# A decoder trunk's expert loop and closing sums: order of copies, products and normalisation changed

### Which function is being tuned?

```python
weights of the six experts: w = w / jnp.sum(w, axis=-1, keepdims=True) * ROUTED_SCALE
...
    def block(inp):
        xb, gb = inp
        a = jnp.einsum('td,edf->tef', xb, w_gate)
        u = jnp.einsum('td,edf->tef', xb, w_up)
        return jnp.einsum('tef,efd->td', jax.nn.silu(a) * u * gb[..., None], w_down)
    ...
    shared = (jax.nn.silu(t @ s_gate) * (t @ s_up)) @ s_down
    return (routed + shared).reshape(b, s, d)
...
        x = x + g2 * _moe(h, ...)
    return _rms(x, norm_final)
```

### Which lines change?

Seven edits go together. In the loop VectorE makes the second remainder before it gates the wide rows. After the loop it gates the first wide half ahead of the multiplication of the shared expert's weights, and the second half behind it. The last narrow activation is turned between the two halves of the last down product, and the last narrow product goes to bank 7 without a wait. The shared expert's products for block 3 move from ahead of the first sum to between the sums of blocks 1 and 2. In the last block TensorE sums two rows and not three, and VectorE four. Block 2 is normalised by VectorE in one instruction after the last block's additions, no longer by ScalarE and GpSimd.

```diff
@@ -330,7 +330,8 @@
         w_raw = [pieces(ringf, w_at[b]) for b in range(2)]
         w_shd = w_raw[0][0].rearrange("p (m n) -> p m n", m=2)
         diag = w_raw[0][1].rearrange("p (i k t) -> p i k t", i=TT, t=P)
-        SUMMED = (3, 3, 3, 3)
+        LAST_NARROW = 7
+        SUMMED = (3, 3, 3, 2)
         w_hi, w_lo = pieces(arenap, 0), pieces(arenap, 6144)
         re.at = 12288
         nfin = re.take(D)
@@ -834,7 +835,7 @@
             pool.wait_ge(sem("xg_loaded1"), 16 * more + 32)
             pool.wait_ge(sem("xg_loaded0"), 16 * more + 32)
             pool.wait_ge(sem("extra_loaded"), 128)
-            for i in range(TT - 1):
+            for i in range(TT - 2):
                 pool.wait_ge(sem("xn_ready"), TT + i + 1)
                 g.tensor_tensor(x[:, i, :], x[:, i, :], nfin, ALU.mult).then_inc(sem("out_ready"), 1)
 
@@ -1381,19 +1382,20 @@
                 pe.wait_ge(sem("acte_ready"), 2 * i + 2)
                 nc.tensor.transpose(bank[6][:, 0:P], acte[1][:, 0:P], ident[:, :]).then_inc(sem("acte_turned"), 1)
 
-            def down_narrow(i):
+            def down_narrow(i, out=4):
 
                 w = w_raw[1][2].rearrange("p (m n) -> p m n", m=2)
                 pe.wait_ge(sem("ae_hi_ready"), 2 * i + 2)
                 pe.wait_ge(sem("w_loaded12"), 16 * i + 16)
-                pe.wait_ge(sem("y_read"), 4 * i + 4)
+                if out == 4:
+                    pe.wait_ge(sem("y_read"), 4 * i + 4)
                 for m in range(2):
                     for n in range(2):
-                        ins = mm(bank[4][NARROW * n:NARROW * n + NARROW, :], ae[:, m, :], w[:, m, 512 * n:512 * n + 512],
+                        ins = mm(bank[out][NARROW * n:NARROW * n + NARROW, :], ae[:, m, :], w[:, m, 512 * n:512 * n + 512],
                                  start=(m == 0), stop=(m == 1))
                 ins.then_inc(sem("down_used"), 1)
 
-            def down(i):
+            def down(i, turn_between=False):
 
                 hi, lo = (w[2].rearrange("p (m n) -> p m n", m=2) for w in (w_hi, w_lo))
                 pe.wait_ge(sem("ae_hi_ready"), 2 * i + 1)
@@ -1407,6 +1409,8 @@
                     for q, (s_, w) in enumerate(terms):
                         ins = mm(bank[4 + n][:, :], s_, w, start=(q == 0), stop=(q == 5))
                     ins.then_inc(sem("down_used" if n else "y_begun"), 1)
+                    if turn_between and n == 0:
+                        act_turn_narrow(i)
 
             pe.wait_ge(sem("xg_loaded0"), 16)
             for half in range(2):
@@ -1434,9 +1438,8 @@
                 turn_narrow()
                 act_turn(i + 1)
             gate_up_narrow(more)
-            down(more)
-            act_turn_narrow(more)
-            down_narrow(more)
+            down(more, turn_between=True)
+            down_narrow(more, LAST_NARROW)
 
             def shared_down(i):
                 for n in range(2):
@@ -1449,21 +1452,21 @@
 
                 pe.wait_ge(sem("wkdiag_ready"), sum(SUMMED[:i + 1]))
                 pe.wait_ge(sem(f"yk_loaded{i}0"), 16)
-                if i == 3:
-                    pe.wait_ge(sem("yk_loaded32"), 16)
                 for n in range(2):
                     for k in range(SUMMED[i]):
                         ins = mm(bank[2 * i + n][:, :], diag[:, i, k, :], yk[i][k][:, 512 * n:512 * n + 512],
                                  start=False, stop=(k == SUMMED[i] - 1))
                 ins.then_inc(sem("sum_ready"), 1)
 
-            for i in (0, 1, 3):
-                shared_down(i)
+            shared_down(0)
+            shared_down(1)
             sum_rows(0)
             pe.wait_ge(sem("y_read"), 4 * more + 6)
             shared_down(2)
-            for i in (1, 2, 3):
-                sum_rows(i)
+            sum_rows(1)
+            shared_down(3)
+            sum_rows(2)
+            sum_rows(3)
 
 
         @block.scalar
@@ -1836,7 +1839,7 @@
                 act.wait_ge(sem("rows_ready"), TT + i + 1)
                 link(A(sq_out, x[:, i, :], ACT.Square, accum_out=stat[:, i:i + 1]))
                 A(stat[:, 4 + i:5 + i], stat[:, i:i + 1], ACT.Sqrt, scale=1.0 / D, bias=epsc[:, 0:1]).then_inc(sem("rms_ready"), 1)
-                if i < TT - 1:
+                if i < TT - 2:
                     act.wait_ge(sem("rstd_ready"), i + 2)
                     A(x[:, i, :], x[:, i, :], ACT.Copy, scale=stat[:, 4 + i:5 + i]).then_inc(sem("xn_ready"), 1)
 
@@ -2503,10 +2506,10 @@
 
             branch_gate = modB[:, 3, :]
 
-            def store_y(i):
+            def store_y(i, halves=(0, 1)):
 
                 dve.wait_ge(sem("y_stored0"), 16 * i + 16)
-                for n in range(2):
+                for n in halves:
                     if n:
                         dve.wait_ge(sem("down_used"), 2 * i + 2)
                     else:
@@ -2514,13 +2517,13 @@
                     s_ = slice(512 * n, 512 * n + 512)
                     v.tensor_tensor(ys[0][:, s_], bank[4 + n][:, :], branch_gate[:, s_], ALU.mult).then_inc(sem("y_read"), 1)
 
-            def store_narrow(i):
+            def store_narrow(i, out=4):
 
                 dve.wait_ge(sem("y_stored1"), 16 * i + 16)
                 dve.wait_ge(sem("down_used"), 2 * i + 3)
                 for n in range(2):
                     s_ = slice(512 * n, 512 * n + 512)
-                    v.tensor_tensor(ys[1][0:NARROW, s_], bank[4][NARROW * n:NARROW * n + NARROW, :], branch_gate[0:NARROW, s_],
+                    v.tensor_tensor(ys[1][0:NARROW, s_], bank[out][NARROW * n:NARROW * n + NARROW, :], branch_gate[0:NARROW, s_],
                                     ALU.mult).then_inc(sem("y_read"), 1)
 
             def act_turned(i):
@@ -2540,19 +2543,20 @@
                 gated(i, 1)
                 turned(i + 1)
                 weights_lo(i + 1, 0)
+                weights_lo(i + 1, 1)
                 store_y(i)
-                weights_lo(i + 1, 1)
 
                 gated(i + 1, 0)
                 store_narrow(i)
                 weights_lo(i + 1, 2)
             act_turned(more)
             gated(more, 1)
+            store_y(more, halves=(0,))
             dve.wait_ge(sem("extra_loaded"), 144)
             v.tensor_tensor(w_shd, w_shd, branch_gate.rearrange("p (o n) -> p o n", o=1).to_broadcast([P, 2, D]), ALU.mult
                             ).then_inc(sem("mr_ready"), 1)
-            store_y(more)
-            store_narrow(more)
+            store_y(more, halves=(1,))
+            store_narrow(more, LAST_NARROW)
 
             dve.wait_ge(sem("extra_loaded"), 128)
             def root_inverse(i):
@@ -2572,9 +2576,14 @@
                 k0, last = SUMMED[i], TOPK - (i == TT - 1)
                 dve.wait_ge(sem(f"yk_loaded{i}{k0}"), 16)
                 for k in range(k0, last):
+                    if i == TT - 1 and k == 3:
+                        dve.wait_ge(sem("yk_loaded33"), 16)
                     link(add_row(i, k))
                     if i and k == k0 + 1:
-                        root_inverse(i - 1).then_inc(sem("rstd_ready"), 1)
+                        if i < TT - 1:
+                            root_inverse(i - 1).then_inc(sem("rstd_ready"), 1)
+                        else:
+                            link(root_inverse(i - 1))
                 dve.wait_ge(sem("sum_ready"), i + 1)
                 for h in range(2):
                     s_ = slice(512 * h, 512 * h + 512)
@@ -2584,10 +2593,14 @@
                     dve.wait_ge(sem("yk_loaded35"), 16)
                     ins = add_row(i, TOPK - 1)
                 ins.then_inc(sem("rows_ready"), 1)
+            def normed(i):
+                dve.wait_ge(sem("out_ready"), i)
+                v.scalar_tensor_tensor(out=x[:, i, :], in0=x[:, i, :], scalar=stat[:, 4 + i:5 + i], in1=nfin,
+                                       op0=ALU.mult, op1=ALU.mult).then_inc(sem("out_ready"), 1)
+
+            normed(TT - 2)
             link(root_inverse(TT - 1))
-            dve.wait_ge(sem("out_ready"), TT - 1)
-            v.scalar_tensor_tensor(out=x[:, TT - 1, :], in0=x[:, TT - 1, :], scalar=stat[:, 3 + TT:4 + TT], in1=nfin,
-                                   op0=ALU.mult, op1=ALU.mult).then_inc(sem("out_ready"), 1)
+            normed(TT - 1)
 
 
 # ---- launch: one core; inputs and outputs as the reference has them ----
```

### Where does the old version spend its time?

The page is one execution under the profiler, slowest core; times in us unless marked ns, Lnnn a source line. Parts: engine busy times, 40 slices in busy tenths (PEclk is TensorE's granted clock), DMA queues, the critical chain, the costliest instruction groups (busy, mean ns, idle before and its releaser), DMA issues.

```text
span 1367.6 us, 19356 instructions
## 1 busy us (share of the span) xinstructions
PE 1247.1 (91%) x6456; PEld 864.0 (63%) x6456; DVE 865.1 (63%) x1250; ACT 529.3 (39%) x707; POOL 351.7 (26%) x326
## 2 busy tenths in 40 slices
PE   4799999989998989999989999999899999999995
PEld 1597788555644468889956666665565665666642
DVE  1649685669997737445676666665665566666645
ACT  3723431444334643222312444444344443444402
POOL 1200100012411000000002455444444344555522
PEclk9899999899999999999999999999999999999998
DMA  9325322103216242325217999999999999999966
GB/s 312 97 94 169 109 62 85 31 16 105 81 49 243 78 159 90 92 92 184 72 75 259 411 401 408 392 390 403 398 389 384 371 382 366 373 367 366 344 244 255
DMA packets 126632, 314.55 MB, mean 230 GB/s; under 512 B 20277, under 2 KB 57466, under 8 KB 122106
## 3 DMA queue, kind: packets, MB, share of 16 engines
q1 hardware_dynamic: 112250, 288.73, 57.7%
q0 software_dynamic: 14336, 25.20, 5.0%
HBM read 308.62 MB, written 30.41 MB: 248 GB/s over the span
## 4 chain that ended last, share of the span: by engine, by line
PE 48%; DMA 24%; DVE 14%; issue 6%; ACT 4%; SPq 3%; POOL 0%; DVEq 0%; ACTq 0%; POOLq 0%
DMA ring<-in_exp_w_up 20%; PE bank L927 17%; PE bank L932 8%; PE bank L1367 5%; DVE arena_parts L2474 3%; PE bank L1392 2%; ACT arena_parts L1779 2%; DVE arena L2200 2%; DVE top L2199 1%; DMA arena<-y_dram 1%; DVE arena L2515 1%; PE bank L1354 1%; PE bank L874 1%; DMA arena<-in_ada_w 1%; PE bank L1173 1%
## 5 line engine op out<-in xcount | busy, mean ns | idle before, releaser
L2474 DVE TENSOR_TENSOR arena_parts<-ring,arena_parts 128x2048 fp32r<-128x2048 f32 x93 | 212.3, 2283 | 31.6 <-ACT arena_parts L1779 30.2
L927 PE MATMUL bank<-hT_parts,ring_parts 128*128 128x512 f32 x344 | 144.5, 420 | 4.6 <-DVE arena L2143 3.5
L1367 PE MATMUL bank<-ring,oTA 128*64 128x256 f32 x992 | 119.5, 388 | 23.9 <-DMA ring<-in_exp_w_up 13.2
L927 PE MATMUL bank<-x_parts,ring_parts 128*128 128x512 f32 x344 | 138.5, 402 | 0.0
L1803 ACT ACTIVATE oTB<-bank 128x256 f32<-128x256 f32 (+1 forms) x62 | 20.6, 332 | 283.2 <-PE bank L1354 154.3
L811 POOL DMA_INDIRECT y_dram<-arena,row_of x62 | 97.1, 1566 | 125.4 <-DVE arena L2515 96.0
L1779 ACT ACTIVATE arena_parts<-ring 128x2048 fp32r<-128x2048 f32 x62 | 116.9, 1919 | 4.6 <-DMA ring<-in_exp_w_up 4.6
L797 POOL COPY tok_of<-toks 128x1 int32 (+1 forms) x62 | 79.5, 1282 | 122.6 <-PE bank L1337 108.3
L1367 PEld LDWEIGHTS bank<-ring,oTA 128*64 128x64 f32 x992 | 68.6, 138 | 66.7 <-DMA ring<-in_exp_w_up 24.2
L1499 ACT ACTIVATE ring_parts<-ring 128x2048 fp32r<-128x2048 f32 (+1 forms) x38 | 64.8, 1712 | 115.0 <-DMA ring<-in_w_in 73.6
L2501 DVE TENSOR_TENSOR oTB<-bank,oTB 128x256 f32<-128x256 f32 (+1 forms) x62 | 22.2, 358 | 125.9 <-ACT oTB L1803 125.9
(11 more groups left out here) (448 smaller groups left out, 2344.1 us busy)
## 6 DMA issues: line engine op xcount, KB each, us to landing
ring<-in_exp_w_gate SPq DMA_DIRECT2D x124, 512.0 KB, 7.6
ring<-in_exp_w_up SPq DMA_DIRECT2D x124, 512.0 KB, 13.4
ring<-in_exp_w_down SPq DMA_DIRECT2D x62, 1024.0 KB, 12.6
ring<-in_w_in SPq DMA_DIRECT2D x25, 1024.0 KB, 5.4
ring<-in_ada_w SPq DMA_DIRECT2D x16, 1024.0 KB, 5.7
arena<-in_ada_w SPq DMA_DIRECT2D x4, 2048.0 KB, 16.6
arena<-y_dram SPq DMA_DIRECT2D x4, 1536.0 KB, 11.1
x<-in_x SPq DMA_DIRECT2D x2, 2048.0 KB, 13.1
```

The lines of the kernel that those rows point to most:

```text
L927: mm(out, w if weights_left else t, t if weights_left else w, start=(j == 0 and k == 0), stop=False)
L1367: ins = mm(bank[3][r_, 0:FF].rearrange("p (g f) -> p g f", g=2), xe[:, 4 * k + j, :], w[:, :, j, tile_cols(h)], start=(k == 0 and j == 0), ...
L2474: v.tensor_tensor(w_lo[k], w_raw[0][k], w_hi[k].bitcast(F32), ALU.subtract).then_inc(sem("gu_lo_ready" if k < 2 else "down_lo_ready"), 1)
```

### What were the times without the change?

| what | us |
|---|---|
| median of three runs | 1367.18 |
| the profiled execution's own time | 1369.74 |
| its span in the trace | 1367.6 |
| TensorE busy in the span | 1247.1 |
| VectorE busy in the span | 865.1 |
| last expert step's down product on TensorE begins | 1305.29 |
| last scatter (narrow) begins on GpSimd | 1315.35 |
| first load of expert rows issued | 1317.42 |
| last block's sum of three rows on TensorE, 12 instructions | 1348.00 to 1356.37 |
| last store issued after a VectorE instruction that ends | 1362.03 |

### What was predicted before the run?

The prediction took TensorE (92 to 95% busy) and the DMA engines as both close to the limit in the expert loop. Its terms, 4.5 + 2 + 3.1 = 9.6 us, led from 1367.2 to 1357.6; it predicted 1358 us, between 1351.5 and 1363.5.

### Did it help?

Change in run time: -0.42%.

Over 22 runs of each kernel the changed one took 1363.78 us in the median (1358.12 to 1369.64), the kernel before 1369.47 us (1362.77 to 1376.35). The ratio is 0.9958, with a 95% interval of 0.9943 to 0.9973: 5.7 us faster. The forecast was 1358 us with 1351.5 to 1363.5, so the time lies 0.3 us outside the range. The forecast gain of 9.6 us was counted from 1367.2 us, the median of three runs; over 22 runs the kernel before is 2.3 us slower than that.

A forecast was written before the change was run, and what follows sets the result against it.

The forecast's parts named there:

- The loop, 4.5 us forecast: In the expert loop, the second remainder ahead of the gated copies saves 4.5 of TensorE's 11.0 us waiting for remainders.
- The earlier scatter, 2 us forecast: At the last expert step, the narrow product starts near 1308.6 us; scatter and all row loads move by about 2 us.
- The last block's sum in time, 3.1 us forecast: In the last block, two rows on TensorE end VectorE's 3.17 us wait; its sum comes 3.1 us earlier.
- the normalisation of block 2 costs VectorE nothing there: In the last block, block 2's normalisation on VectorE (1.28 us) hides behind ScalarE's square.
- The most likely case of the forecast: Whole kernel: faster by over 0.5%, chance 0.66, against 0.29 for within 0.5% and 0.05 for slower.
- The prediction's other figure: If the loop is limited by the DMA alone, only the end's 5 us are left, giving 1362 us.

### Why was the prediction wrong, and where it was right?

The main cause of the 5.7 us: the kernel before did not end with its last store but with GpSimd. GpSimd's closing DRAIN, an instruction at the end of its program, takes 12.93 us from the start of GpSimd's last work, in all eight traces, and that last work was block 2's multiplication. In the kernel before the DRAIN ended 2.5 us after the last store was done. With nothing changed but that VectorE does this multiplication, the kernel was 3.3 us faster (1367.81 to 1364.5 us, ratio 0.9974, 0.9957 to 0.9991); with it alone put back on GpSimd in the changed kernel, only 0.7 us of the gain were left (ratio 0.9994, 0.9972 to 1.0015, where the whole change has 0.9958).

**The loop, 4.5 us forecast.** This step failed. The prediction kept the removed wait for VectorE's remainders in the steps that showed no wait for a load. With the new order alone the kernel took 1369.58 against 1370.93 us (ratio 1.0001, 0.9977 to 1.0026). In the traces the 29 intervals take 533.2 to 534.5 us with the new order (three traces) and 534.7 to 537.8 us with the old (three traces), 2.4 us less in the mean. The reason is the bytes: at 382 GB/s and 18.5 us a step moves about 7.1 MB, and a step of 17.2 us would need about 411 GB/s. The loop comes near that only in its first four steps (406 GB/s, and these do take 17.2 us); after them it moves 384 GB/s. So a step without a wait before is not a step with room: made shorter, it meets the same loads a little earlier, and the wait comes in that step or in a later one. TensorE's waits for weights rose by 10.4 us while those for remainders fell by 9.4. With one of about seven MB left out per step, the same edit took 19.6 us off the loop, 0.68 us in every step. That is more than the 0.4 us that the matmuls waited, because the weight loads ahead of them had waited for up to 0.8 us for the second remainder. Why the rate falls after the first steps isn't shown.

**The earlier scatter, 2 us forecast.** Right in size by the traces, not confirmed by time. The profiled pair shows 0.96 us (15.74 to 14.78 us from the last narrow gate product to the first row load), but over five traces with the old end the mean is 16.5 us, and over three with the new end 14.5 us. Three of the five old ones are at 16.9 to 17.2 us: there the narrow product, after 2.7 to 3.4 us of idle time, ran at a mean granted clock of 0.57 to 0.77 and took 2.42 to 3.38 us. In the other two (15.65 and 15.74 us), after 2.6 and 2.7 us of idle time, it took 1.94 us at full clock. The new end has no such idle time. So about 1.2 us of the 2 is the wait that the prediction priced; the rest goes with the lowered clock and longer idle times, which it did not mention, and that the sum came out at 2 is luck.

**The last block's sum in time, 3.1 us forecast.** This step failed twice. Its size was off: from the first row load to the end of VectorE's last instruction five traces with three rows on TensorE show 43.4 us in the mean, three with two rows 42.9 us: 0.5 us. VectorE's wait of 3.17 us for TensorE, which the prediction took whole, was a matter of that one trace, where TensorE's sum took 8.36 us at a mean granted clock of 0.64, most of it at 0.50. In four other traces with the same sums the wait was 0.20, 1.88, 0.19 and 1.95 us. And the one more row for VectorE did not fit into the gap before: in the changed kernel VectorE began on the last block's fourth row 34.3 us after the first load, and before 33.0 us. Its path was off as well: in the kernel before this wait did not hold the end. GpSimd's last multiplication hung on a reciprocal that VectorE made ahead of the wait (1353.07 us; the wait ended at 1356.40), and VectorE's side, its store included, was done 2.5 us before GpSimd. In the changed kernel with only block 2's multiplication back on GpSimd, VectorE did not wait for the last block's sum, its store was done at 1361.8 us, and the kernel still went on to 1365.6 us. That the normalisation of block 2 costs VectorE nothing there was right: it stands while ScalarE squares the last block.

**The kernel's last microseconds, not in the sum.** The prediction took VectorE's last instruction for the end. From there to the end of the span it was 5.6 to 6.7 us in the five traces where GpSimd had block 2, and 3.0 to 3.1 us in the three where it hadn't: 3.4 us that the forecast lacked.

So the direction held. The most likely case of the forecast, faster by over 0.5%, did not come: it is 0.42%. The size came from one wait that moves and one that varied and lay beside the path, and the largest real term was missing. The prediction's other figure, 5 us and 1362 us if the DMA limits the loop, lies near the measured gain of 5.7 us, but by luck: its 5 us are the scatter's 2 and the sum's 3.1, and the largest part was GpSimd's end.

What stays open: added up by traces the four terms give 2.4 + 2.0 + 0.5 + 3.4 = 8.3 us, more than the timed 5.7 us with its interval of 3.7 to 7.8 us. The first three make 4.9 us, and the kernel that has just these took 0.7 us less than before (interval 2.1 us slower to 3.8 us faster). The stretch ahead of the loop, the same program in all, differs by up to 9.8 us between traces, so sums of stretches are not exact. Another reason may be the clock: over all runs the mean granted clock was 0.9692 against 0.9717 with the new loop order alone, and 0.9702 against 0.9733 with block 2 put back, but 0.9710 against 0.9717 and 0.9731 against 0.9733 in the two kernels with the old order and the loop's full loads. That the new order lowers the clock and so gives back part of its gain is not shown. The earlier scatter and the last block's sum never ran apart.

### What carries over to other kernels?

Before crediting a removed wait in a loop, divide the bytes of a step by the rate that the loop reaches over most of its length: if the shorter step would need more than that, the wait only changes its name, and a kernel with fewer bytes in it shows what the edit is worth. A wait near the end that comes with a lowered clock is to be read in several traces before it is priced whole. And look at what each queue does after its last instruction: work on the engine that closes slowest must end early, even if nothing in the chain of waits names it, and until it does, time saved on other engines behind the start of that work is worth nothing.

### What did the runs show of the hardware?

- GpSimd's closing DRAIN lasts 12.926 to 12.944 us from the start of its last instruction (2.35 us of work), in eight traces. In the same traces the closing DRAIN of VectorE lasts 1.32 to 1.33 us, that of ScalarE 0.32 to 0.33 us, that of TensorE's weight loads 5.4 to 8.3 us and that of the queue of the stores 12 to 13 ns. What GpSimd's waits for isn't shown; whether it is as long without the scatters and gathers ahead was not tried.
- VectorE's 128x1024 addition takes 1.28 us alone and 1.49 to 3.17 us where it starts during GpSimd's multiplication of the same size, which takes 2.34 to 2.37 us either way. In the four traces where the last block's last addition met block 2's multiplication this way, it ended 1.08 to 1.09 us after the multiplication, so it paid most of the overlap. With the new loop order alone GpSimd's busy time fell by 46.3 us (351.7 to 305.4), with the same work. The Trainium skill, page "GPSIMD Engine Reference", section "Specifications", says that GpSimd shares its SBUF interfaces with VectorE and names VectorE instructions with two SBUF inputs; the traces agree, as the addition has two.
- The DMA busy share was 1.01 with all bytes and 0.96 to 0.97 with a seventh fewer, where no step was held by a load. A share this near to 1 doesn't tell whether the loads limit a loop; equal steps do.
- The row loads moved 400 GB/s over 34 us (1318 to 1352 us, before). The Trainium skill, page "DMA: Bandwidth & Descriptors", section "Where 436 GB/s comes from", puts the HBM limit of one core at about 358 GB/s, half of what a stack gives its two cores, and that of the ports at 435 GB/s; here the program's one core passed the first and stayed below the second.
